# Order of the first weight and table transfers in a two-group diffusion trunk on eight cores

## The chip, the cores and the metric

The kernel runs on the eight cores of one Trainium2 chip. Each core has five engines that run their own instruction streams: TensorE (PE in the profile), VectorE (DVE), ScalarE (ACT), GpSimd (POOL) and SyncE (SP). They meet at semaphores. SyncE and GpSimd here also issue the transfers: what SyncE issues goes through the queue that the profile calls q1 hardware_dynamic, what GpSimd issues through q0 software_dynamic, and both are carried by the core's 16 DMA engines. The metric is device time in microseconds, of the slowest of the eight cores. Lower is better.

## What is computed

The reference is a trunk of two layers, with one set of weights for two kinds of tokens: context tokens of new requests (prompts) and noisy latent tokens. Layer 0 has a Hyena branch (gated long convolutions by Fourier transform) and a differential attention branch, layer 1 has grouped-query attention. Each layer normalises its input and modulates it with a shift, a scale and a gate that come from a product of the conditioning with `w_mod`:

```python
def adaln_in(x, g, mod):
    shift, scale, gate = jnp.split(mod[:, None, :], 3, axis=-1)
    return rms_norm(x, g) * (1 + scale) + shift, gate
...
hp, gate_p = adaln_in(xp, norm_g[layer], cond_ctx @ w_mod[layer] + b_mod[layer])
...
hy_u, hy_g, q, k, v, df_g = jnp.split(h @ w_in, EV_SPLITS, axis=-1)
u = short_conv(hy_u, conv_w, conv_b)
z, g1, g2 = jnp.split(u, 3, axis=-1)
for o, g in enumerate((g1, g2)):
    z = g * bidir_long_conv(z, filt[:, o, 0], filt[:, o, 1], skip[o])
```

There are 32 prompts of 256 tokens with a model width of 1024, and 4 latent requests of 1024 tokens. The filters `filt` come from a small network with sines, whose last weights are `hy_w3`.

## The kernel before

Cores with an odd number run the role "prompts", those with an even number the role "latents". A prompts core holds two groups of 1024 tokens, P and Q, each 8 tiles of 128 tokens by 1024 channels in float32, `x_of[g][:, t, :]`.

Every engine runs a program written out by hand, in order; nothing is reordered by a scheduler. Names such as `ld_x3` (a token tile has landed), `mb0` to `mb3` (first modulation weights) and `ld_inv` (inverse table) are semaphores.

The opening of the prompts program works like this.

- SyncE (`setup` of its program, line 1467 on) issues without any wait: the float identity, `vecB`, `zposP`, `w1s`, `vecA`, `w2s`, the skip row, `delta`, `lamrow` and the bf16 identity, then group P's tiles 0 to 3, the forward Fourier table `FfP`, tiles 4 to 7 and the inverse table `FinvP`, then the tiles of Q, each of which waits for one step of P's projection.
- GpSimd issues `w3b` (the last filter weights), the four pieces of the first modulation weights (`first_fill`, 1 MB each as written, converted from float32 to bf16 on the way), four blocks of `ev_w_in` (512 KB each as written, converted too), and then blocks that wait for the projection to free a buffer. The first of the four modulation pieces waits for token tile 2.
- ScalarE runs the sines and the windows, then for each token tile the square with a sum, a logarithm and an exponential, which give the tile's reciprocal root (L1605, L1679, L1682).
- VectorE makes the sine arguments, the filter taps, then scales tiles (L2092) and copies transposed tiles out of PSUM into `hT` (L2069).
- TensorE follows the list `FRONT`: filter steps "S", transposes of two tiles "X" (L716), the modulation products "M" (L697), after which "H" on VectorE and ScalarE applies shift and scale to `hT`. Then comes `conv` (L884), the projection for the Hyena branch, 16 column steps whose weights are the `ev_w_in` blocks.

```python
FRONT = [("S", 0), ("S", 1), ("S", 2), ("X", 0), ("X", 2), ("S", 4), ("X", 4), ("X", 6), ("S", 3), ("M", 0),
         ("M", 1), ("M", 2), ("M", 3), ("H", 0)]
```

"S", 3 forms half of the filter spectrum with the table `FfP` (L839, L843). The transposes go to two PSUM banks, so those of tiles 6 and 7 wait until VectorE has copied tiles 4 and 5 out. On VectorE the scalings of tiles 4 to 7 stand ahead of those copies. `FinvP` is read by `fft_p` (waits for `ld_inv`), behind the whole of `conv`.

Of the kernel before, what the change touches and what calls it, by code (L numbers as in the profile page):

```python
# [28 lines left out]
class Marks:  # L29
# [12 lines left out]
    def done(self, sem, key=None, by=1):  # L42

        self.count[sem] = self.count.get(sem, 0) + by
        if key is not None:
            self.points[sem, key] = self.count[sem]
        return self.sems[sem], by
# [70 lines left out]
def write_program(known):  # L118
# [4 lines left out]
    def din(name, shape, dt=F32):  # L123
        return nc.dram_tensor(name, list(shape), dt, kind="ExternalInput").ap()
# [32 lines left out]
    d_FfP = din("FfP", [128, 2, 512], BF16)  # L157
    d_FinvP = din("FinvP", [128, 4, 256], BF16)
# [10 lines left out]
    with ExitStack() as st:  # L169
# [32 lines left out]
        FfP = wide[:, 2048:3072].rearrange("p (a b) -> p a b", a=2)  # L202
        FinvP = wide[:, 3072:4096].rearrange("p (a b) -> p a b", a=4)
# [29 lines left out]
        def write_role(role, marks):  # L233

            done = marks.done
# [1087 lines left out]
            def gpsimd_program(gp):  # L1323
                pool = Line(gp, marks)
# [16 lines left out]
                    gp.dma_start(out=modw[j % nmw], in_=d_wlate[j]).then_inc(*done(f"mw{j % nmw}", j, 16))  # L1341

                def first_fill(f):
                    if role == "prompts" and f == 0:
                        pool.wait_ge("ld_x2", "P")
                    if role == "latents" and f >= 2:
                        pool.wait_ge("mod_pe", (0, 2 * (f - 2)))
                    gp.dma_start(out=first_w[f].rearrange("p (b kk) c -> p b (kk c)", b=2),
                                 in_=d_wmod[f].rearrange("b p x -> p b x")).then_inc(*done(f"mb{f}", "all", 16))
# [33 lines left out]
                for f in range(2):  # L1383
                    first_fill(f)
# [6 lines left out]
                for f in range(2, 4):  # L1391
                    first_fill(f)
# [62 lines left out]
            def sync_program(sy):  # L1455
# [11 lines left out]
                def setup():  # L1467
# [19 lines left out]
                    for g, d in (("S", d_xs), ("P", d_xp), ("Q", d_xp[NPS * LP:])):  # L1487
                        if g not in groups:
                            continue
                        for t in range(8):  # L1490
                            if g == "Q":
                                sp.wait_ge("conv_pe", ("P", t, 1))
                            sy.dma_start(out=x_of[g][:, t, :], in_=d[t * 128:(t + 1) * 128, :]).then_inc(
                                *done(f"ld_x{t}", g, 16))
                            if g == "P" and t in (3, 7):
                                for dst, src in (((FfP, d_FfP),) if t == 3 else ((FinvP, d_FinvP),)):
                                    sy.dma_start(out=dst, in_=src).then_inc(
                                        *done("ld_tab" if t == 3 else "ld_inv", "all", 16))
                    if role == "latents":
                        piece(d_FfS[3], 8)  # L1500

# [57 lines left out]
                def final():  # L1559
                    store(groups[-1])  # L1560
                    sp.wait_ge("yout", "all")
                    if role == "prompts":
                        for j in range(4):
                            sp.wait_ge(f"kout{j}", "end")
                        for j in range(4, 8):
                            sp.wait_ge(f"kout{j}", "end")

                setup()
                for g in groups:
                    if g == "S":  # L1570
# [1169 lines left out]
        role = nc.partition_id() % 2  # L2740
# [175 lines left out]
```

## Time and profile before

| What | us |
|---|---|
| Median of 3 runs | 800.7 (799.69 to 801.42) |
| Span of the profiled execution, slowest core (core 3) | 798.9 |
| Cores 1, 3, 5, 7 (prompts) | 795.1 to 798.9 |
| Cores 0, 2, 4, 6 (latents) | 746.7 to 753.0 |
| TensorE busy on core 3 | 689.8 (86%) |
| VectorE, ScalarE busy | 483.9 (61%), 440.3 (55%) |
| GpSimd busy | 113.8 (14%) |

The profile is one execution, seen from its slowest core, with times from that core's first instruction. The median of the runs is 1.8 us above the profiled span. The shares are means over stages of different kinds; the change is made in the first 60 us, so that stretch is read by itself. The profile gives for every transfer the time of its issue and the time from issue to landing, and for each stretch the packets that each queue moved.

### The profile page before, as it was taken

The page shows a single profiled execution, that of the slowest core. Times are in us where ns is not written, and L with a number is a line of the kernel's source. Part 1 is how long each engine was busy: PE and PEld are TensorE (multiplying, and loading weights), DVE is VectorE, ACT ScalarE, POOL GpSimd, SP SyncE. Part 2 cuts the span into 40 slices and gives each one's busy share as a digit, 9 for nine tenths or more (in the row PEclk, how much of TensorE's full clock was granted, in tenths as well). Part 3 has the DMA queues.
Part 4 walks back from the last instruction along what each step waited for, and adds up shares of the span by engine and source line. Part 5 has one row for each costly group of instructions (what it writes and reads, how often), then busy time and mean ns, then how long its engine had stood idle before and what let it go on. Part 6 is the DMA issues. An engine that isn't in the chain of part 4 may idle for free.

```text
span 798.9 us, 14621 instructions; the slowest of 8 cores (746.7 to 798.9 us)
## 1 busy us (share of the span) xinstructions
PE 689.8 (86%) x4852; PEld 399.6 (50%) x4852; DVE 483.9 (61%) x926; ACT 440.3 (55%) x932; POOL 113.8 (14%) x108
## 2 busy tenths in 40 slices
PE   2289999999859899999898879889897999898993
PEld 0144444466636654444576656535544654463551
DVE  4844767775448857758853388743543673561584
ACT  2525686523367655553532568469545548944552
POOL 2000100110034400101100324101005510000000
PEclk9999999999968999999999979999999999999997
DMA  7994843479470015715766430039543004375022
GB/s 231 184 178 125 215 84 54 81 126 184 126 119 2 2 17 91 131 27 80 132 118 153 113 68 1 1 57 184 129 85 53 2 1 82 75 178 196 1 107 108
DMA packets 36571, 77.98 MB, mean 98 GB/s; under 512 B 3753, under 2 KB 21835, under 8 KB 36236
## 3 DMA queue, kind: packets, MB, share of 16 engines
q0 software_dynamic: 16448, 45.88, 34.9%
q1 hardware_dynamic: 20044, 31.10, 11.5%
q8 instruction: 42, 0.69, 0.4%
q14 instruction: 37, 0.30, 0.1%
HBM read 101.87 MB, written 20.97 MB: 154 GB/s over the span
## 4 chain that ended last, share of the span: by engine, by line
PE 59%; DVE 17%; ACT 12%; issue 7%; DMA 3%; DVEq 0%; SPq 0%; ACTq 0%; POOLq 0%
PE pball L1016 13%; PE pball L884 13%; PE pball L1241 10%; PE pball L1107 8%; DVE sb_region L2283 4%; PE pball L1197 3%; ACT sb_region L1840 3%; ACT sb_region L1843 2%; DVE sb_region L2286 2%; PE pball L716 2%; PE pball L1139 2%; DMA sb_wbuf<-ev_w_in 2%; ACT sb_region L1877 2%; DVE sb_ring L2596 1%; ACT sb_region L1921 1%
## 5 line engine op out<-in xcount | busy, mean ns | idle before, releaser
L1921 ACT ACTIVATE sb_region<-pball 128x1024 bf16<-128x1024 f32 x64 | 63.3, 1015 | 35.8 <-PE pball L1139 35.6
L1016 PE MATMUL pball<-sb_hT,sb_wbuf 128*128 128x512 bf16 x320 | 73.6, 379 | 4.3 <-DMA sb_wbuf<-ev_w_in 2.9
L1016 PE MATMUL pball<-sb_region,sb_wbuf 128*128 128x512 bf16 x320 | 74.8, 383 | 2.8 <-DMA sb_wbuf<-ev_w_in 2.8
L2196 DVE SCALAR_TENSOR_TENSOR sb_region<-sb_region,sb_vA 128x1024 f32<-128x1024 f32 x24 | 30.8, 1285 | 34.1 <-ACT sb_region L1771 34.1
L1241 PE MATMUL pball<-sb_wide,sb_ybuf 128*128 128x256 bf16 (+1 forms) x256 | 49.0, 337 | 1.2 <-DVE sb_ybuf L2607 0.9
L1016 PEld LDWEIGHTS pball<-sb_hT,sb_wbuf 128*128 128x128 bf16 x320 | 30.4, 98 | 38.8 <-issue 5.2
L1016 PEld LDWEIGHTS pball<-sb_region,sb_wbuf 128*128 128x128 bf16 x320 | 30.7, 98 | 37.3 <-issue 3.9
L1197 PE MATMUL pball<-sb_region 128*128 128x130 bf16 x512 | 39.0, 234 | 11.4 <-DVE sb_ring L2576 10.2
L2283 DVE TENSOR_TENSOR sb_region<-sb_region,sb_spec 128x1024 bf16<-128x1024 bf16 x64 | 40.0, 687 | 12.8 <-ACT sb_region L1820 10.4
L1715 ACT ACTIVATE sb_ring<-sb_x 128x1024 bf16<-128x1024 f32 (+1 forms) x32 | 33.1, 1036 | 23.8 <-DVE sb_x L2646 18.6
L1862 ACT ACTIVATE sb_region<-pball 128x512 bf16<-128x512 f32 x40 | 23.1, 599 | 38.0 <-PE pball L1016 38.0
L2425 DVE CAST sb_region<-pball 128x256 bf16<-128x256 f32 x48 | 20.2, 423 | 38.1 <-ACT sb_ring L1911 25.6
L1197 PEld LDWEIGHTS pball<-sb_region 128*128 128x128 bf16 x512 | 33.6, 104 | 15.7 <-issue 15.0
L1771 ACT ACTIVATE sb_region<-sb_region,sb_vB,sb_vA 128x1024 f32<-128x1024 f32 x24 | 29.8, 1241 | 18.6 <-DVE sb_region L2203 18.0
L1765 ACT COPY sb_region<-pball 128x512 f32<-128x512 f32 x48 | 27.0, 576 | 22.8 <-PE pball L884 22.2
L716 PE MATMUL pball<-sb_ident_b,sb_region 128*128 128x128 bf16 x192 | 18.0, 256 | 21.5 <-DVE sb_region L2092 14.7
L2557 DVE RECIPROCAL sb_small<-pball 128x6 f32<-128x6 f32 x32 | 6.0, 188 | 49.7 <-PE pball L1197 49.7
L2646 DVE TENSOR_TENSOR sb_x<-pball,sb_x 128x512 f32<-128x512 f32 x52 | 35.5, 682 | 0.7 <-PE pball L1241 0.7
L1948 ACT ACTIVATE sb_region<-sb_ring,sb_small 128x128 bf16<-128x128 bf16 x64 | 24.9, 390 | 19.0 <-DVE sb_ring L2576 18.8
L1241 PE MATMUL pball<-sb_region,sb_ybuf 128*128 128x256 bf16 (+1 forms) x192 | 33.7, 325 | 0.0
L1911 ACT COPY sb_ring<-pball 128x256 f32<-128x256 f32 x48 | 17.7, 373 | 28.9 <-DMA ngv<-sb_ring 11.5
L1820 ACT CAST sb_region<-pball 128x1024 bf16<-128x1024 f32 x32 | 30.5, 1021 | 5.2 <-PE pball L983 4.1
(216 smaller groups left out, 1490.4 us busy)
## 6 DMA issues: line engine op xcount, KB each, us to landing
sb_wbuf<-ev_w_in POOLq DMA_DIRECT2D x20, 512.0 KB, 7.5
sb_x<-xp SPq DMA_DIRECT2D x16, 512.0 KB, 5.3
y_p<-sb_x SPq DMA_DIRECT2D x16, 512.0 KB, 3.3
sb_wbuf<-od_w_in POOLq DMA_DIRECT2D x14, 512.0 KB, 6.7
sb_ring<-ev_w_in POOLq DMA_DIRECT2D x12, 512.0 KB, 7.5
sb_x<-w_mod_first POOLq DMA_DIRECT2D x4, 1024.0 KB, 24.1
sb_modw<-w_mod_late POOLq DMA_DIRECT2D x8, 512.0 KB, 6.5
sb_ring<-w_mod_late POOLq DMA_DIRECT2D x8, 512.0 KB, 6.5
```

The source lines that it names most:

```text
L716: mm = te.transpose(pbh[bank][:, j * 128:(j + 1) * 128], xn[:, j * 128:(j + 1) * 128], ident_b[:])
L884: mm = te.matmul(pb[b], wb[:, kc, c2 * 128:(c2 + 1) * 128], xT[:, kc, tb * 512:(tb + 1) * 512], start=(kc == 0), stop=(kc == 7))
L1016: mm = te.matmul(pb[b], wb[:, kc, c2 * 128:(c2 + 1) * 128], HT(*a.tag)[:, kc, tb * 512:(tb + 1) * 512], start=(kc == 0), stop=(kc == 7))
L1107: mm = te.matmul(pb[b][:, 0:256], HT(g, l)[:, kc, n * 128:(n + 1) * 128], wb[:, kc, :], start=(kc == 0), stop=(kc == 7))
L1197: mm = te.matmul(pb[b][:, c:c + 130], E[e % 8][:, col:col + 128], a.Va[:, kt, kv, :], start=(u, b) not in opened, stop=last, skip_group_ch ...
L1241: mm = te.matmul(pb[b][:, c0 % 512:c0 % 512 + n], ybuf[:, kc, t * 128:(t + 1) * 128], w[:, kc, :], start=(kc == 0), stop=(kc == 7))
L1715: ac.activation(junk[:, c0:1024], x_of[g][:, t, c0:1024], AF.Square, accum_out=ss[:, t:t + 1]).then_inc(*done("ada_act", (g, l + 1, "sq", t)))
L1820: ac.copy(Xp[n % 2][c], pball[:, b * 512:(b + 2) * 512].rearrange("p (s c) -> p s c", s=2)).then_inc(*done("fft_act", (g, "x", o, sp, j, c)))
L1921: ac.activation(E[i % 8], pball[:, b * 512:(b + 2) * 512], AF.Exp, scale=a.scale).then_inc(*done("att_act", (a.tag, "E", i)))
L2196: ve.scalar_tensor_tensor(hy.U, rw[:, :, 0:hy.seglen], vA[:, 88 + cc:89 + cc], hy.U, ALU.mult, ALU.add).then_inc(*done("conv_dve", (g, "U1 ...
L2283: ve.tensor_tensor(p, x, kk, ALU.mult).then_inc(*done("fft_dve", (g, "prod", o, sp, j)))
L2646: ve.tensor_tensor(x_of[g][:, t, c], pb[b], x_of[g][:, t, c], ALU.add).then_inc(*done("wout_dve", (g, l, "x", t, i)))
```

## The change

In the prompts role, GpSimd no longer waits for token tile 2 ahead of the first modulation piece. SyncE no longer issues the inverse table behind P's tile 7; it issues it behind Q's tile 0. The latents role is unchanged.

```diff
                 def first_fill(f):
-                    if role == "prompts" and f == 0:
-                        pool.wait_ge("ld_x2", "P")
                     if role == "latents" and f >= 2:
                         pool.wait_ge("mod_pe", (0, 2 * (f - 2)))
...
-                            if g == "P" and t in (3, 7):
-                                for dst, src in (((FfP, d_FfP),) if t == 3 else ((FinvP, d_FinvP),)):
-                                    sy.dma_start(out=dst, in_=src).then_inc(
-                                        *done("ld_tab" if t == 3 else "ld_inv", "all", 16))
+                            if g == "P" and t == 3:
+                                sy.dma_start(out=FfP, in_=d_FfP).then_inc(*done("ld_tab", "all", 16))
+                            if g == "Q" and t == 0:
+                                sy.dma_start(out=FinvP, in_=d_FinvP).then_inc(*done("ld_inv", "all", 16))
```

GpSimd's order at the start of the prompts program, before. `sb_wide<-hy_w` is `w3b`, `sb_x<-w_mod_first` a modulation piece (its buffer is group Q's token memory), `sb_wbuf` and `sb_ring` are the weight buffers of the projection.

```order
L1382 DMA sb_wide<-hy_w 64x2048
L1348 DMA sb_x<-w_mod_first 128x2x2048 [waits ld_x2]
L1348 DMA sb_x<-w_mod_first 128x2x2048 x3
L1334 DMA sb_wbuf<-ev_w_in 128x2048 x2
L1334 DMA sb_ring<-ev_w_in 128x2048 x2
L1334 DMA sb_wbuf<-ev_w_in 128x2048 [waits conv_pe] x2
```

The same place now.

```order
L1380 DMA sb_wide<-hy_w 64x2048
L1346 DMA sb_x<-w_mod_first 128x2x2048 x4
L1334 DMA sb_wbuf<-ev_w_in 128x2048 x2
L1334 DMA sb_ring<-ev_w_in 128x2048 x2
L1334 DMA sb_wbuf<-ev_w_in 128x2048 [waits conv_pe] x2
```

The order is the same; one wait is gone, so that nine transfers are issued in a row with no wait ahead of them.

SyncE's order from the last small loads on, before.

```order
L1480 DMA sb_region<-delta 128x512
L1481 DMA sb_lamrow<-df_lambda 1x256
L1483 DMA sb_ident_b<-ident_bf 128x128
L1493 DMA sb_x<-xp 128x1024 x4
L1497 DMA sb_wide<-FfP 128x1024
L1493 DMA sb_x<-xp 128x1024 x4
L1497 DMA sb_wide<-FinvP 128x1024
L1493 DMA sb_x<-xp 128x1024 [waits conv_pe] x8
```

And now.

```order
L1478 DMA sb_region<-delta 128x512
L1479 DMA sb_lamrow<-df_lambda 1x256
L1481 DMA sb_ident_b<-ident_bf 128x128
L1491 DMA sb_x<-xp 128x1024 x4
L1494 DMA sb_wide<-FfP 128x1024
L1491 DMA sb_x<-xp 128x1024 x4
L1491 DMA sb_x<-xp 128x1024 [waits conv_pe]
L1496 DMA sb_wide<-FinvP 128x1024
L1491 DMA sb_x<-xp 128x1024 [waits conv_pe] x7
```

The inverse table has moved behind one tile that waits for the projection. All other transfers keep their places.

## Rows read from the trace of the kernel before

**Rows 1.** Spans of the cores, with the mean granted TensorE clock.

```profile
core 2: 749.2 us, clock 0.958
core 3: 798.9 us, clock 0.967
```

**Rows 2.** Chain that ended last, start us, us, what, 0 to 120.

```profile
4.03 4.08 DMA sb_w1s<-hy_w
```

**Rows 3.** Transfers by line: count, KB each, us from issue to landing.

```profile
sb_wide<-hy_w POOLq DMA_DIRECT2D x1, 256.0 KB, 4.6
...
sb_x<-xp SPq DMA_DIRECT2D x1, 512.0 KB, 17.4
...
sb_x<-w_mod_first POOLq DMA_DIRECT2D x1, 1024.0 KB, 32.3
```

**Rows 4.** Timeline of both issuing queues: start us, us; last row by tile.

```profile
3.14 0.65 POOL L1382 DMA_DIRECT2D sb_wide<-hy_w  x1 [2.45 <-issue]
...
11.76 0.43 SPq L1493 DMA_DIRECT2D sb_x<-xp  x1
...
15.02 2.90 POOL L1348 DMA_DIRECT2D sb_x<-w_mod_first  x4 [11.23 <-DMA sb_x<-xp]
...
61.49 31.41 SPq L1493 DMA_DIRECT2D sb_x<-xp  x8
...
L1348 POOL DMA_DIRECT2D sb_x<-w_mod_first x4: 728/732/741, 15.0 to 17.2; - x4
```

**Rows 5.** Timeline of ScalarE, VectorE and TensorE, 31 to 62 us.

```profile
31.91 1.04 ACT L1605 ACTIVATE sb_region<-sb_x 128x1024 bf16<-128x1024 f32 x1
...
33.52 0.20 ACT L1682 ACTIVATE sb_rs_P<-sb_rs_P 128x1 f32<-128x1 f32 x1
...
39.05 2.73 DVE L2092 TENSOR_SCALAR sb_region<-sb_x,sb_rs_P 128x1024 bf16<-128x1024 f32 x4
...
50.59 3.60 PE L697 MATMUL pball<-sb_sc,sb_x 128*128 128x2 bf16 x128
55.75 5.65 PE L884 MATMUL pball<-sb_hT,sb_wbuf 128*128 128x512 bf16 x16 [1.55 <-DVE sb_hT L2062]
```

**Rows 6.** Queues in 20 to 30 us: packets, MB, share of 16 engines.

```profile
q0 software_dynamic: 294, 1.14, 74.7%
q1 hardware_dynamic: 296, 0.88, 28.8%
```

**Rows 7.** The same on core 0 (latents), 14 to 26 us.

```profile
q0 software_dynamic: 418, 1.64, 86.7%
q1 hardware_dynamic: 424, 0.44, 15.9%
```

**Rows 8.** Queues on core 3, 8 to 15 us.

```profile
q1 hardware_dynamic: 824, 2.31, 99.4%
```

**Rows 9.** Queues on core 3, 0 to 6.5 us.

```profile
q0 software_dynamic: 60, 0.24, 24.9%
q1 hardware_dynamic: 311, 0.15, 8.5%
```

**Rows 10.** Queues on core 3, 0 to 62 us.

```profile
q0 software_dynamic: 1744, 6.55, 64.6%
q1 hardware_dynamic: 2332, 5.27, 26.6%
```

**Rows 11.** Queues on core 3, 60 to 62 us.

```profile
q0 software_dynamic: 14, 0.02, 6.6%
```

**Rows 12.** Busy time by stretch, with clock, DMA share and GB/s.

```profile
3.00:10.00 7.00, 1.94 (x4) 0.65 (x4) 1.28 (x9) 0.00 (x0) 0.65 (x1) 1.00 0.76 142
15.00:20.00 5.00, 1.86 (x4) 0.42 (x4) 3.95 (x11) 3.52 (x6) 4.98 (x8) 1.00 1.05 334
```

**Rows 13.** Queues on core 3, 19 to 20 us.

```profile
q0 software_dynamic: 9, 0.04, 40.4%
```

**Rows 14.** Queues on core 3, 0 to 8 us.

```profile
q1 hardware_dynamic: 666, 0.39, 20.1%
```

## The prediction, made before the change was run

> **What bounds the kernel now.** I read the spans of all cores first. The four cores that work on the prompts end at 795 to 799 us, the four on the latents at 747 to 753 us [rows 1]. The metric is the slowest core, so the opening of the prompts program counts, and a change there of less than 40 us on the latents side would not show.
>
> Next the chain that ended last, in order of time [rows 2]. In the first 56 us it holds one wait for a transfer, the load of `w1s`, 4.08 us that end at 8.1. After that it passes through VectorE and TensorE work without a transfer: scaling of the token tiles, their transposes, the filter spectrum, 3.60 us of modulation products at 50.59, then the first projection (`conv`) at 55.75 [rows 5], from where the chain is TensorE's own projection work until 118 us. So whatever delays 55.75 moves the rest; and what arrives earlier without being in this chain gives nothing.
>
> Then the landings, since the change moves transfers. Tile 7 of the tokens, issued at 11.76, takes 17.4 us and lands at 29.2; its square on ScalarE begins at 31.91. The fourth piece of modulation weights, issued at 17.2, takes 32.3 us and lands at 49.5 [rows 3, 4]. TensorE reaches the first modulation product at 50.59 with no idle time put down to a transfer [rows 5]. The wait of 11.23 us on GpSimd's queue [rows 4] is thus a wait that nobody on the chain inherits: even the last of the four pieces lands 1.1 us ahead of the first product, and it is only wanted for the last quarter of them.
>
> **What is removed.** The wait of 11.23 us. The four modulation fills (1 MB each as written) and the four `ev_w_in` fills behind them are issued some 11 us earlier. By the rows above, the gain on the chain is 0: TensorE comes to the modulation products at 50.59 because of the work ahead of them, in program order. Moving the inverse table behind the first tile of sequence group Q takes 256 KB out of the stretch; it is first wanted after the convolution projection, past 118 us, and SP gets to its new place at about 61.5 us [rows 4], so it lands some 50 us ahead of its use: 0. It stands ahead of seven Q tiles, each of which waits for its own step of the projection anyway and is squared in the second half of it: 0.
>
> **What is added.** The transfers of the two queues now overlap from the start, and this is the term that counts. In 20 to 30 us of before both queues had work: the GpSimd queue moved 294 packets, the SP queue 296 [rows 6]. On a latents core, where two of the same fills are issued ahead of most of SP's loads, 14 to 26 us shows 418 against 424, though SP's were mostly small there [rows 7]. So one packet of each queue goes by turns, whatever their sizes. The small packets pay for it: a turn with a weight packet costs 12 us x 16 engines / 421 = 0.456 us with small loads, and 10 x 16 / 295 = 0.54 us with token tiles, while the SP queue alone needs 7 x 16 / 824 = 0.136 us a packet [rows 8]. Here the Trainium skill agrees with the rows: "DMA: Bandwidth & Descriptors", section "Queues, rings and completion order", states that each engine goes round-robin between the queues it has work for, packet by packet.
>
> The count, per DMA engine. Up to 62 us the SP queue moves 2332 packets (the last of them well before), of them 311 by 6.5 us, just before `w3`, the one fill ahead of the weights, has landed (3.14 plus 4.6 us) [rows 3, 4, 9, 10]. Of the remaining 2021 the inverse table (128 rows and an end packet for each of 16 engines, 144) goes away: 1877, or 117 per engine. The nine transfers from tile 0 to tile 7, with the forward table, are 81 of these, the small loads ahead of them 36. GpSimd's queue has 1744 in all, 60 by then: 1684, or 105 per engine [rows 9, 10]. By turns: 36 x 0.456 = 16.4 us; then 69 turns with tiles, 69 x 0.54 = 37.3 us; then 12 SP packets alone, 1.6 us. From 6.5 us that ends at 61.8 us. Tile 7, now at 29.2, would land at about 62.
>
> Two checks bound this. First, total work: before, the last fill packets ran until about 60 us (14 packets in 60 to 62) [rows 11], and the engines were busy 0.76 of 3 to 10 us and about full in 20 to 30 us [rows 6, 12]. If mixing costs nothing, the stream ends some 0.6 us earlier for the table and up to 1.0 us for filled gaps: 58.5 to 59. Second, the start of the weight packets: before, the fills were issued from 15.02, but their packets begin only in 19 to 20 us, with 9 [rows 4, 13]. With the same 4.5 us after an issue at 3.8, SP has until 8.3 us alone; it then has 666 packets and some more done [rows 14], of 2188 without the table; that leaves 94 per engine, and 13 x 0.456 + 81 x 0.54 = 49.7 us gives 58.
>
> The Trainium skill ("SBUF — State Buffer", section "A bandwidth-pool intuition that's wrong (but worth ruling out)" and the box ahead of it) says that GpSimd can't write descriptors while VectorE holds their shared port. VectorE was busy 3.95 of those 5 us and 1.28 of 3 to 10 us [rows 12], so by this rule the lag of 4.5 us would not be there in the new place and the figure of 62 would hold, not 58.
>
> I take 61 us for tile 7, nearer the full count, since `w3`, issued at 3.14, has moved 60 packets by 6.5 [rows 4, 9]; bounds 58 and 62.
>
> From tile 7 to the projection the order of the engines is fixed, and rows give each step [rows 5]: square, read, logarithm, exponential on ScalarE 31.91 to 33.72, 1.8 us; scaling 0.75 us; from the end of the four scalings (39.05 + 2.73 = 41.78) through two copies, 16 transposes, the spectrum, the modulation products and the shift to 55.75, 14.0 us. VectorE scales all of tiles 4 to 7 ahead of the copies that free the banks for the transposes of 6 and 7, so none of these 14 us can start before tile 7. Sum 16.6 us. The old landing left 55.75 - 16.6 - 29.2 = 10 us of slack, so the limit is a landing at 39.2 us. With 61: the projection starts at 77.6, **21.8 us later**. With 58 it is 18.8, with 62 it is 22.8.
>
> Does another thing become later still? Tile 3 would land near 42; the filter work of VectorE behind it (about 8 us from 31 to 39 before) is over by 54, ahead of tile 7. The small loads end near 23 us, which delays `w1s`, `vecA`, `w2s` and the sines, but all of that stands ahead of the first tile. They hide behind the tiles. The weights of the projection land by 62, ahead of 77. Behind 118 us the order is as before and everything is relative to the projection, so I let the delay pass through whole.
>
> **Rivals.**
> A, the forecast: turns from the start, +19 to +23 us: 819.5 to 823.7.
> B, SP's loads are served first. For it: from 15 us until some point in 19 to 20 us SP's backlog ran alone, with fills issued. If this was a rule of the queues and not a lag of descriptors, tile 7 lands by about 21 and nothing is late. It decides at 39.2 us: below it the time is 800.7, not slower. Against it: the equal counts on both kinds of core. One more reading gives this time: the Trainium skill, same DMA page, "Rules for kernel authors", advises to issue a DMA early, compute, and wait late, which by itself would make an early request free; the rows show other loads in the way.
> C, in between: small SP packets slip through two for one. Then 117 SP packets pass beside 58 fills: 58 x 0.41 + 117 x 0.15 = 41 us, tile 7 at 48, +9 us: 810. The row with small loads speaks against it, 418 against 424.
> D, the change gives what it was meant to: faster. The products would have to be waiting for weights; the chain has no such wait. With no row to price it, I put it at under 2 us.
>
> **How the numbers follow.** The profiled run has a span of 798.9, the median is 800.7; I add the delay to the median: 800.7 + 21.8 = 822.5. Chances: A 0.78, C 0.08, B 0.07, a worse case (fills ahead of their turn, later transfers caught in a bad place) 0.04, D 0.03. The range: A with its bounds and 3 us for later waits on transfers that may shift, 815 to 827; I stretch the low end to 811 for part of C. A difference within 0.2% (1.6 us) is about what a measurement of this kernel can't tell from none. Slower 0.90, same 0.07, faster 0.03.
>
> **What would show it.** Right: about equal packets of both queues from 7 us on; tile 0 landing near 28 instead of 12; the square of tile 7 begins around 61 with ScalarE waiting for `xp`; the `conv` projection near 77; modulation weights landed long before TensorE asks. Wrong: if tile 7 lands before 39, or if the projection starts late but the later stages shorten their waits on transfers.

## The result, and the profile after

The change makes the kernel slower: 1.0206 times the time before, with a 95% interval of 1.0174 to 1.0238. On 800.7 us that is 16.5 us, between 14 and 19. Some executions of either kernel fall into a slower state in which a die shows a lower granted clock; of the runs outside it, which alone are compared, two of the changed kernel took 817.83 and 818.61 us, and four of before took 799.69 to 801.42, 17.5 us less by the plain means. The forecast was 822.5 us, in a range of 811 to 827. The profiled execution has a span of 817.0 us, against 798.9 before: 18.1 us more.

Two of the spans of the cores after, with the mean granted clock; they answer to [rows 1]:

```profile
core 2: 748.9 us, clock 0.957
core 3: 817.0 us, clock 0.966
```

The latents cores did not move (749.2 us before, 748.9 after on core 2), nor did the granted clock. The 18 us belong to the prompts role.

The chain that ended last, after, core 3, in order of time (start us, us, what); it answers to [rows 2]:

```profile
12.96 46.76 DMA sb_x<-xp
...
73.23 3.40 PE pball L697 x128
78.17 5.74 PE pball L884 x16
```

Before, the opening of this chain was VectorE and TensorE work behind one small load. Now one transfer of a token tile fills it, 46.76 us that end at 59.72 (12.96 + 46.76). It is tile 6, whose square on ScalarE begins at 59.80 and is followed at once by that of tile 7. Tile 7's own transfer, issued at 17.1 as the last one, is a row by itself:

```profile
sb_x<-xp SPq DMA_DIRECT2D x1, 512.0 KB, 43.9
```

It lands at 61.0 where it landed at 29.2 before [rows 3, 4].

The queues of core 3 after, each line packets, MB and share of the 16 DMA engines. First 8 to 15 us, where before SyncE's queue was alone with 824 packets [rows 8]; then 20 to 30 us, as [rows 6]; then 58 to 60 us; then 0 to 62 us, as [rows 10]:

```profile
q0 software_dynamic: 332, 1.29, 91.8%
q1 hardware_dynamic: 311, 0.26, 15.8%
...
q0 software_dynamic: 274, 1.05, 71.6%
q1 hardware_dynamic: 285, 0.86, 28.5%
...
q1 hardware_dynamic: 141, 0.48, 60.1%
q0 software_dynamic: 2, 0.00, 1.0%
...
q0 software_dynamic: 1744, 6.55, 65.3%
q1 hardware_dynamic: 2188, 5.01, 26.1%
```

From 8 us to about 56 us both queues move nearly the same number of packets, whatever those carry (278 against 275 in 30 to 40 us, 332 against 328 in 40 to 50). Only as GpSimd's queue runs empty does SyncE's get ahead, 137 packets against 50 in 56 to 58 us, and that is 3 to 5 us ahead of tile 7's landing. The totals are those counted ahead: 1744 packets again, and 2332 less 144 for the table.

Timeline of core 3 after (start us, us, engine, line, operation, in brackets the idle time ahead and what ended it); it answers to [rows 4, 5]:

```profile
3.79 2.91 POOL L1346 DMA_DIRECT2D sb_x<-w_mod_first  x4
...
29.00 1.06 ACT L1603 ACTIVATE sb_region<-sb_x 128x1024 bf16<-128x1024 f32 x1 [7.04 <-DMA sb_x<-xp]
...
61.53 1.04 ACT L1603 ACTIVATE sb_region<-sb_x 128x1024 bf16<-128x1024 f32 x1
...
73.02 3.60 PE L697 MATMUL pball<-sb_sc,sb_x 128*128 128x2 bf16 x128
...
78.17 5.74 PE L884 MATMUL pball<-sb_hT,sb_wbuf 128*128 128x512 bf16 x16 [1.55 <-DVE sb_hT L2060]
```

The squares shown are those of tiles 0 and 7; that of tile 3 begins at 44.45. Tile 7 was squared at 31.91 before [rows 5] and is at 61.53 now, 29.6 us later; the first 7.2 us of this went into slack, time that the fixed order of the engines had left between that square and the work behind it, and 22.4 us reach the projection. ScalarE is idle 26.6 us in this stretch, in 7 waits for `xp`. The first modulation weights are issued at 3.79, and TensorE asks for them at 73.02.

How the 22.4 us fare behind the projection, on core 3, by rows of TensorE in the two chains:

| Work of TensorE | before | after | later by |
|---|---|---|---|
| first `conv` projection, P | 55.75 | 78.17 | 22.4 |
| start of layer 0's attention projection (L997, x16) | 141.83 | 164.18 | 22.4 |
| a step of it ahead of a wait for weights (L1016, x8) | 191.29 | 213.64 | 22.4 |
| the next such step, behind that wait (L1016, x8) | 201.84 | 221.47 | 19.6 |
| output projection of P (L1241, first products) | 241.94 | 258.62 | 16.7 |
| Q's attention projection (L997, x16) | 373.73 | 390.12 | 16.4 |
| layer 1 (L1016, x128) | 573.79 | 590.47 | 16.7 |
| end of span | 798.9 | 817.0 | 18.1 |

So the delay stays whole for 135 us and then shrinks at two waits for weights. The first is 7.92 us of transfer from 193.69 on in the chain of before. Its end, and the second wait from issue to use, in the timeline of before:

```profile
201.84 1.89 PE L1016 MATMUL pball<-sb_hT,sb_wbuf 128*128 128x512 bf16 x8 [2.87 <-DMA sb_wbuf<-ev_w_in]
...
221.69 0.89 POOL L1353 DMA_DIRECT2D sb_hT<-ev_w_out  x1 [23.61 <-PE pball L1107]
...
233.14 2.29 DVE L2638 TENSOR_TENSOR sb_hT<-sb_hT,sb_gate_bc 128x2048 bf16<-128x2048 bf16 x1 [2.78 <-DMA sb_hT<-ev_w_out]
```

After, the step at 221.47 has no wait in front:

```profile
221.47 1.89 PE L1016 MATMUL pball<-sb_hT,sb_wbuf 128*128 128x512 bf16 x8
```

and the second is in the chain:

```profile
241.32 8.86 DMA sb_hT<-ev_w_out
```

Before, TensorE waited 2.87 us for the projection's weights; now they are there. The output weights took 11.3 us from issue to landing before and take 8.9 now. The granted clock falls to between 0.5 and 0.9 in this stretch of both kernels, but from the landing to the first output products it is 8.9 us before and 8.4 after, so at most 0.5 us of what comes back can be the clock's. What adds the last 1.4 us between layer 1 and the end is open.

### The profile page after: what moved, and what is told of

Same layout as the page of the kernel before. It is cut to its first block, busy times and chain, and to the rows that moved or that the text cites. A ratio compares the mean times of both kernels' runs of the same rounds, so it can differ in the third digit from the quotient of the medians.

```text
span 817.0 us, 14620 instructions; the slowest of 8 cores (747.1 to 817.0 us)
## 1 busy us (share of the span) xinstructions
PE 691.9 (85%) x4852; PEld 399.8 (49%) x4852; DVE 484.3 (59%) x926; ACT 441.4 (54%) x932; POOL 113.8 (14%) x108
## 4 chain that ended last, share of the span: by engine, by line
PE 56%; DVE 14%; ACT 12%; DMA 9%; issue 6%; SPq 1%; DVEq 0%; ACTq 0%; POOLq 0%
PE pball L1016 13%; PE pball L1241 11%; PE pball L884 10%; PE pball L1107 8%; DMA sb_x<-xp 6%; DVE sb_region L2281 4%; PE pball L1197 3%; ACT sb_region L1838 3%; ACT sb_region L1841 2%; DVE sb_region L2284 2%; PE pball L716 2%; PE pball L1139 2%; ACT sb_region L1875 2%; DMA sb_region<-ev_w_out 1%; PE pball L1148 1%
## 5 line engine op out<-in xcount | busy, mean ns | idle before, releaser
L1016 PE MATMUL pball<-sb_region,sb_wbuf 128*128 128x512 bf16 x320 | 75.2, 385 | 3.0 <-DMA sb_wbuf<-ev_w_in 3.0
L1016 PE MATMUL pball<-sb_hT,sb_wbuf 128*128 128x512 bf16 x320 | 73.6, 379 | 1.6 <-DVE sb_gate_bc L2627 1.4
L1241 PE MATMUL pball<-sb_wide,sb_ybuf 128*128 128x256 bf16 (+1 forms) x256 | 49.2, 338 | 1.2 <-DVE sb_ybuf L2605 0.9
L1016 PEld LDWEIGHTS pball<-sb_region,sb_wbuf 128*128 128x128 bf16 x320 | 30.8, 99 | 37.9 <-issue 4.8
L1016 PEld LDWEIGHTS pball<-sb_hT,sb_wbuf 128*128 128x128 bf16 x320 | 30.3, 98 | 36.1 <-issue 2.5
L1763 ACT COPY sb_region<-pball 128x512 f32<-128x512 f32 x48 | 27.0, 577 | 22.5 <-PE pball L884 21.9
L716 PEld LDWEIGHTS pball<-sb_ident_b,sb_region 128*128 128x128 bf16 x192 | 14.7, 116 | 48.8 <-issue 48.3
L1334 POOL DMA_DIRECT2D sb_wbuf<-ev_w_in x20 | 10.8, 542 | 177.7 <-PE pball L884 128.2
```

What stands on the lines that cost most here:

```text
L716: mm = te.transpose(pbh[bank][:, j * 128:(j + 1) * 128], xn[:, j * 128:(j + 1) * 128], ident_b[:])
L1016: mm = te.matmul(pb[b], wb[:, kc, c2 * 128:(c2 + 1) * 128], HT(*a.tag)[:, kc, tb * 512:(tb + 1) * 512], start=(kc == 0), stop=(kc == 7))
L1241: mm = te.matmul(pb[b][:, c0 % 512:c0 % 512 + n], ybuf[:, kc, t * 128:(t + 1) * 128], w[:, kc, :], start=(kc == 0), stop=(kc == 7))
```

## The experiments

All ratios are against the kernel before on the same chip, with 95% intervals. The edits touch the prompts role only; each profile, where nothing else is said, is of its slowest core, and line numbers shift a little with each edit.

**1. Only the table moved.** The wait is put back into the changed kernel:

```diff
                 def first_fill(f):
+                    if role == "prompts" and f == 0:
+                        pool.wait_ge("ld_x2", "P")
```

> The changed kernel with the wait for token tile 2 put back, the inverse table still behind Q's tile 0. Theory (turns): the whole loss comes from the fills that now take turns with the token tiles, so with the wait back tile 7 lands at 28 to 29.5 us, the projection starts at 55.5 to 56, and the time is that of before within 0.2%. Rival (table): if the moved table costs something, in the projection or at the transform that reads it, part of the loss of about 16 to 18 us stays; then the projection still starts near 55.7 but the time is 2 us or more above before.

Measured: 0.9998 [0.9974, 1.0022]; the projection starts at 55.84 on core 3. Moving the inverse table costs and gives nothing that these runs can tell.

**2. Only the wait removed.** The table is put back behind tile 7 of P:

```diff
-                            if g == "Q" and t == 0:
+                            if g == "P" and t == 7:
                                 sy.dma_start(out=FinvP, in_=d_FinvP).then_inc(*done("ld_inv", "all", 16))
```

> The changed kernel with the inverse table back behind tile 7, the wait still gone. Theory (turns): the table is queued behind tile 7, so tile 7 lands at 59 to 61 us as in the changed kernel, the projection starts at 77.5 to 79, and the time is 16 to 18 us above before. Rival (table): if moving it made part of the loss, the time falls by that part; if its 144 packets still matter, the fills end later by less than 1 us and nothing waits for them.

Measured: 1.0218 [1.0153, 1.0284]. Timeline, core 7:

```profile
59.52 1.04 ACT L1603 ACTIVATE sb_region<-sb_x 128x1024 bf16<-128x1024 f32 x1
...
76.17 4.06 PE L884 MATMUL pball<-sb_hT,sb_wbuf 128*128 128x512 bf16 x9 [1.56 <-DVE sb_hT L2060]
```

The interval contains that of the change, so the removed wait alone accounts for the whole loss. From tile 7's square to the projection it is 16.65 us, as in the changed kernel (78.17 - 61.53 = 16.64).

**3. How many pieces may go early.** In the changed kernel the first pieces go at once and the rest behind tile 2: two at once, then one at once, where the condition reads `f == 1`.

```diff
                 def first_fill(f):
+                    if role == "prompts" and f == 2:
+                        pool.wait_ge("ld_x2", "P")
```

> Two modulation pieces are requested at once, the other two and the projection's first weights behind token tile 2. Theory (turns), per engine: the 34 packets of two pieces are used up against the 36 packets of the small loads, by about 22 us, tiles 0 to 2 then come alone at 0.136 us a packet and land by about 26. From there it depends on the time from the issue to the first fill packet: with 4.5 us, as in the kernel before, SP moves 33 packets alone and tile 7 lands near 42, 3 us past its limit of 39.2, so the projection starts near 58.5 and the time is 2 to 3 us above before; with 1 us, tile 7 lands near 52 and the time is 10 to 13 us above. Rival (all or nothing: any early request costs the whole): projection near 78, 16 to 18 us above.

> One modulation piece at once, the rest behind token tile 2. Theory (turns): its 17 packets per engine are used up against small loads by 14 us, tile 2 lands near 19.5; with a lag of 4.5 us from issue to first packet tile 7 lands near 35, inside the limit of 39.2, and the time is that of before within 0.2%; with a lag of 1 us it lands near 46 and the time is 5 to 7 us above. Rival (all or nothing): 16 to 18 us above.

Measured: two early 1.0040 [1.0018, 1.0062], one early 1.0006 [0.9985, 1.0028]. Timeline with two early, core 7:

```profile
26.75 1.43 POOL L1348 DMA_DIRECT2D sb_x<-w_mod_first  x2 [21.50 <-DMA sb_x<-xp]
...
43.62 1.06 ACT L1605 ACTIVATE sb_region<-sb_x 128x1024 bf16<-128x1024 f32 x1 [3.15 <-DMA sb_x<-xp]
...
60.28 5.72 PE L884 MATMUL pball<-sb_hT,sb_wbuf 128*128 128x512 bf16 x16 [1.56 <-DVE sb_hT L2062]
```

Timeline with one early, core 1:

```profile
20.59 2.16 POOL L1348 DMA_DIRECT2D sb_x<-w_mod_first  x3 [16.08 <-DMA sb_x<-xp]
...
37.42 1.06 ACT L1605 ACTIVATE sb_region<-sb_x 128x1024 bf16<-128x1024 f32 x1 [3.17 <-DMA sb_x<-xp]
...
56.00 6.19 PE L884 MATMUL pball<-sb_hT,sb_wbuf 128*128 128x512 bf16 x16 [1.55 <-DVE sb_hT L2062]
```

These two show the slack. With one piece early, on core 1, tile 7's square is 5.5 us later than before and the projection 0.1 us (55.94 on core 1 before). With two, on core 7, it is 11.7 us later and the projection 4.5 us (55.81 on core 7 before). The limit forecast for tile 7 was 39.2 us. The square at 37.42 lies below it and costs nothing that a run can tell; the one at 43.62 lies 4.4 us above it and costs 4.5 (60.28 - 43.62 = 16.66 again). The other three prompts cores of that kernel begin the square at 42.37 to 43.30 and start the projection at 56.38 to 57.28, only 0.7 to 1.3 us later than before: TensorE was at its faster pace there, of which more below.

Queues with two early, core 7, in 26 to 30 and in 32 to 33 us:

```profile
q1 hardware_dynamic: 403, 1.21, 99.8%
...
q0 software_dynamic: 26, 0.11, 76.4%
q1 hardware_dynamic: 29, 0.10, 35.1%
```

The second pair was issued from 26.75, and its packets come in numbers only from 31 us on (1 in 30 to 31, 6 in 31 to 32): the lag of some 4.5 us seen before [rows 4, 13] is there again. In those 4.5 us SyncE's queue runs nearly alone.

**4. The wait moved further back,** from tile 2 to tile 7, so that no weight packet runs beside the prompts' tiles.

```diff
                 def first_fill(f):
+                    if role == "prompts" and f == 0:
+                        pool.wait_ge("ld_x7", "P")
```

> The modulation pieces wait for tile 7 instead of having no wait; the table stays moved. Theory (turns): SP's queue has the opening for itself at 0.136 us a packet, tile 7 lands near 20 instead of 59.7, the fills begin after it and end near 60, the last modulation piece lands near 46, ahead of 50.6, so the projection starts at 55.7 and the time is that of before within 0.2%. Rival (weights late): if the modulation weights or the first projection weights are then last, the projection starts later by that, 1 to 6 us.

Measured: 0.9997 [0.9979, 1.0015]. Timeline, core 1:

```profile
23.63 2.90 POOL L1348 DMA_DIRECT2D sb_x<-w_mod_first  x4 [19.74 <-DMA sb_x<-xp]
...
31.81 1.04 ACT L1605 ACTIVATE sb_region<-sb_x 128x1024 bf16<-128x1024 f32 x1
...
55.68 5.69 PE L884 MATMUL pball<-sb_hT,sb_wbuf 128*128 128x512 bf16 x16 [1.55 <-DVE sb_hT L2062]
```

With nothing in their way all tiles are there by 23.6 us, and the last square is at 31.81, as before (31.91): it waits for the squares and the filter work ahead of it on ScalarE, not for the tile. Earlier tiles give nothing either. The wait in the kernel before may stand anywhere from tile 2 to tile 7 as far as whole runs can tell, but at tile 7 the weights have no margin left: on core 7 TensorE waits 2.95 us for the fourth piece, and on cores 3, 5 and 7 the projection starts 0.3 to 1.4 us later than before. There the rival expectation came true in part.

This kernel also bears on the lag. The pieces are issued when SyncE's queue is empty. Queues in 25 to 26 us, then busy time of TensorE, its weight loads, VectorE, ScalarE and GpSimd, with granted clock, DMA share and GB/s, in 24 to 28 us, both on core 1:

```profile
q0 software_dynamic: 13, 0.05, 65.0%
...
24.00:28.00 4.00, 0.77 (x8) 0.80 (x9) 3.90 (x7) 3.24 (x10) 4.00 (x7) 1.00 0.63 89
```

The first packets come 1 to 2 us after the issue on all four prompts cores (on core 1 none by 25.0, 6 by 25.5), although VectorE is busy 3.90 of these 4 us. So a busy VectorE alone does not make the lag of 4.5 us. On core 0 of the kernel before, the lag is there in 37.16 to 41 us, with SyncE's queue full and VectorE busy 3.01 of 37 to 42 us.

**5. Turns by packet, or shares by bytes?** In the changed kernel each modulation piece is loaded as two transfers of half the columns, so each packet carries half:

```diff
-                    gp.dma_start(out=first_w[f].rearrange("p (b kk) c -> p b (kk c)", b=2),
-                                 in_=d_wmod[f].rearrange("b p x -> p b x")).then_inc(*done(f"mb{f}", "all", 16))
+                    for h in range(2 if role == "prompts" else 1):
+                        n = 1024 if role == "prompts" else 2048
+                        gp.dma_start(out=first_w[f].rearrange("p (b kk) c -> p b (kk c)", b=2)[:, :, h * n:h * n + n],
+                                     in_=d_wmod[f].rearrange("b p x -> p b x")[:, :, h * n:h * n + n]).then_inc(
+                            *done(f"mb{f}", "all", 16))
```

> The changed kernel, each modulation piece requested as two transfers of half the columns, so the same bytes in packets of half the size (twice as many). Theory (turns by packet): a token packet now waits for half as long a fill packet, a turn costs about 0.27 us with small loads and 0.34 with tiles, tile 7 lands near 44, the projection starts near 61, and the time is 4 to 6 us above before. Rival (the engines share by bytes or by time): tile 7 stays near 60 and the time 16 to 18 us above before.

Measured: 1.0121 [1.0090, 1.0152]. Queues on core 3 in 20 to 30 and 40 to 50 us:

```profile
q0 software_dynamic: 449, 0.86, 55.0%
q1 hardware_dynamic: 452, 1.54, 49.1%
...
q0 software_dynamic: 473, 1.17, 78.7%
q1 hardware_dynamic: 208, 0.75, 24.6%
```

Timeline of the same core:

```profile
55.52 1.06 ACT L1606 ACTIVATE sb_region<-sb_x 128x1024 bf16<-128x1024 f32 x1 [0.72 <-DMA sb_x<-xp]
...
69.72 5.00 PE L884 MATMUL pball<-sb_hT,sb_wbuf 128*128 128x512 bf16 x16 [1.56 <-DVE sb_hT L2063]
```

**6. Late opening without any moved transfer.** The kernel before, with 50 small fills of an unused tile on VectorE, each waiting for the one ahead, in front of the scaling of tile 4:

```diff
+        idle = sb("idle", [128, 256], F32)
...
                         elif what == "X" and g == "P":
+                            for i in range(50 if k == 4 else 0):
+                                if i:
+                                    dve.wait_ge("filt_dve", ("idle", i - 1))
+                                ve.memset(idle[:], 0.0).then_inc(*done("filt_dve", ("idle", i)))
                             for t in (k, k + 1):
```

> The kernel before, with a chain of 50 VectorE fills of an otherwise unused 128x256 buffer ahead of the scaling of tile 4 (they add nothing to the result): an opening that is about 20 us longer although no transfer is moved before the projection. Background: the changed kernel starts its projection 22.4 us late on the profiled core but its span is only 18.1 us longer; 2.7 us come back at a wait for projection weights near 200 us and 3.4 us around the load of the output weights near 240 us; two early pieces cost 4.5 us at the projection and about 3 at the end. Theory (phase): these loads run beside the transfers of the latents cores, and a later start meets a quieter time whatever its cause; then this kernel gives back 3 to 6 us too. Rival (order): what comes back is due to the changed order of transfers in the opening; then the end is as late as the projection, within 1 us.

An earlier form, with 40 fills of a buffer of twice the size, did not fit into SBUF and gave no result.

Measured: 1.0253 [1.0236, 1.0270]. On core 3 the projection starts 22.5 us later than before (78.23), nearly as in the change (78.17). Its chain and the timeline of TensorE there:

```profile
216.77 5.33 DMA sb_wbuf<-ev_w_in
```

```profile
222.34 1.89 PE L1017 MATMUL pball<-sb_hT,sb_wbuf 128*128 128x512 bf16 x8 [0.28 <-DMA sb_wbuf<-ev_w_in]
...
259.99 1.72 PE L1242 MATMUL pball<-sb_wide,sb_ybuf 128*128 128x256 bf16 x8
```

There the delay is 222.34 - 201.84 = 20.5 us, and at the output projection 259.99 - 241.94 = 18.05 us. The same two waits for weights give back 4.4 us, though the opening's transfers are those of before. So the delay shrinks because P's layer 0 now asks for its weights some 20 us later, and not because of anything in the opening's queues. All four prompts cores, profiled executions:

| Cores 1, 3, 5, 7, mean | projection starts | later by | span | later by |
|---|---|---|---|---|
| before | 55.77 | | 796.6 | |
| changed kernel | 77.10 | 21.3 | 815.7 | 19.1 |
| only the wait removed | 75.19 | 19.4 | 814.3 | 17.7 |
| opening delayed by VectorE | 78.33 | 22.6 | 817.7 | 21.1 |

By these means the give-back is 2.2, 1.7 and 1.5 us, smaller than core 3's 4.3 and than the size expected. It differs from core to core, and core 7 of this experiment even adds 2.2 us at a wait of 13.49 us for weights of layer 1.

One profile of before is a small base, though, and the other profiles give a better one. Four kernels start the projection on time (before, and those of experiment 1, of one piece early and of experiment 4), three start it some 20 us late:

| Prompts cores, mean (lowest to highest) | 16 on time | 12 late |
|---|---|---|
| wait for projection weights near 200 or 220 us | 2.0 (1.2 to 2.9) | 0.5 (0 to 2.3) |
| first projection to first output products | 185.3 (183.1 to 187.2) | 181.9 (180.4 to 184.5) |
| first output products to the end | 556.8 (554.9 to 560.1) | 557.1 (555.3 to 559.4) |

So about 3.4 us come back, 1.5 of them at the first wait, and all of them ahead of the output projection; behind it the late kernels take as long as the others. The return is shown, with and without moved transfers, and its size to within about 1 us. Why the loads are quicker later is not shown.

**7. What would make early weights worth something?** In the last three kernels the work behind the tiles is changed. First, the kernel before with 16 products whose result is not used, in the stretch where TensorE waits for tile 4 to be scaled:

```diff
                         if what == "S":
                             filter_step(k)
+                            if k == 4:
+                                claim(1)
+                                for _ in range(16):
+                                    te.matmul(pb[1], ident_b[:], xn_of("P", 0, 0)[:, 0:512], start=True, stop=True)
```

> The kernel before, with 16 more TensorE products of 128x128 by 128x512 between the second set of filter taps and the transposes of tiles 4 and 5, where TensorE is idle for 6.4 us (their result is not used). In the opening a 512-column product takes 0.43 us, from 60 us on 0.22 us, with a granted clock of 1.00 in both. Theory (TensorE speeds up after steady work): if these products make the fast rate begin earlier, the spectrum (6.4 us) and the first projection steps (about 4 us at the slow rate) shrink, the projection starts 2 to 4 us earlier, and the time is 3 to 6 us below before. Rival: the rate does not change or falls back before the spectrum, and the time is that of before or up to 1 us above.

Measured: 0.9972 [0.9953, 0.9991]. TensorE, core 7:

```profile
33.35 6.12 PE L728 MATMUL pball<-sb_region,sb_ident_b 128*128 128x512 bf16 x16
...
44.70 1.04 PE L843 MATMUL pball<-sb_region,sb_wide 128*128 128x512 bf16 x4
...
52.71 4.97 PE L888 MATMUL pball<-sb_hT,sb_wbuf 128*128 128x512 bf16 x16 [2.41 <-DVE sb_hT L2066]
```

The same spectrum product, four in a row, before:

```profile
46.56 1.89 PE L839 MATMUL pball<-sb_region,sb_wide 128*128 128x512 bf16 x4
```

With the idle time filled, four products take 1.04 us instead of 1.89. Two such products take 0.60 and 1.03 us, so 512 columns take 0.22 instead of 0.43 us, the paces of 2.4 and 1.2 GHz, while the granted clock is given as 1.00 in both. The projection starts 3.1 us earlier than on that core before (55.81). This kernel has the lowest ratio of the study, 0.3% below the one before, a little less than expected, and it owes nothing to transfers.

All four prompts cores have the faster pace here and none in the kernel before. But it also comes by itself: one core each of experiments 1 and 4 and of one piece early shows it without any unused product, and so does core 1 of the changed kernel, where core 3 shows the slower one:

```profile
69.39 1.04 PE L839 MATMUL pball<-sb_region,sb_wide 128*128 128x512 bf16 x4
...
68.99 1.89 PE L839 MATMUL pball<-sb_region,sb_wide 128*128 128x512 bf16 x4
```

Second, the wait kept and the table moved, the modulation products moved ahead to where their weights land, among the transposes; third, the same with 10 and 5 unused products behind products 0 and 3. The first part of the cut is in both, the second in the third kernel only.

```diff
-                FRONT = [("S", 0), ("S", 1), ("S", 2), ("X", 0), ("X", 2), ("S", 4), ("X", 4), ("X", 6), ("S", 3), ("M", 0),
-                         ("M", 1), ("M", 2), ("M", 3), ("H", 0)]
+                FRONT = [("S", 0), ("S", 1), ("S", 2), ("X", 0), ("X", 2), ("S", 4), ("M", 0), ("M", 1), ("X", 4), ("X", 6),
+                         ("M", 2), ("S", 3), ("M", 3), ("H", 0)]
...
                         elif what == "M":
                             first_mods(k, k % 2)
+                            warm = {0: 10, 3: 5}.get(k, 0)
+                            if warm:
+                                claim(1 - k % 2)
+                            for _ in range(warm):
+                                te.matmul(pb[1 - k % 2], ident_b[:], xn_of("P", 0, 0)[:, 0:512], start=True, stop=True)
```

> The kernel before with the inverse table moved (which costs nothing) and the modulation products placed as their weights land, the requests unchanged: products 0 and 1 in TensorE's idle time before the transposes of tile 4, product 2 ahead of the spectrum, product 3 behind it. Theory: two products of 0.9 us leave the chain and the shift does not start earlier, so the projection starts 1.5 to 2 us earlier, near 54, and the time is 1 to 2 us below before, about what can be told from none. Rival: TensorE waits for the weights of product 1, which land near 37, or VectorE's two additions for them hold up the filter work, and nothing is gained or 1 us is lost. This asks whether an earlier landing of the modulation weights is worth anything at all: if product 3 waits for its weights near 49.5, it would be worth up to the gap that then opens.

> The same order, with 10 unused products of 512 columns between modulation products 0 and 1 and 5 behind product 3, to keep TensorE at the rate of 0.22 us per 512 columns. With 16 such products alone the projection started at 52.71 instead of 55.75 and the ratio was 0.9972. Theory: the spectrum takes 3.4 instead of 6.4 us, product 3 then waits for its weights until 49.5, the projection starts at 51.5 to 52.5 and its first steps run at the fast rate; 4 to 6 us below before. Rival: ten products are too few or are followed by too much light work, the rate stays at 0.43 us, and the result is that of the order alone.

Measured: 0.9985 [0.9969, 1.0000] and 0.9981 [0.9965, 0.9998]. TensorE in the second kernel, core 5:

```profile
35.61 0.99 PE L697 MATMUL pball<-sb_sc,sb_x 128*128 128x2 bf16 x32 [1.11 <-DMA sb_x<-w_mod_first]
...
...
54.31 6.46 PE L884 MATMUL pball<-sb_hT,sb_wbuf 128*128 128x512 bf16 x16 [1.56 <-DVE sb_hT L2062]
```

The projection starts 1.3 us earlier than on that core before (55.57); the interval reaches 1, so a gain is not certain. The one wait for modulation weights that an order which asks early can show is 1.11 us, and it lies in front of transposes that wait for VectorE anyway. So even then weights requested sooner have next to nothing to give. In the third kernel the spectrum stayed slow:

```profile
47.49 1.89 PE L844 MATMUL pball<-sb_region,sb_wide 128*128 128x512 bf16 x4
```

Ten products end at 38, two us short of the next transposes. Those at 40.01 were still faster (1.47 us for 16, against 1.86 before), those at 42.59 no longer (1.86). The spectrum stayed slow and the ratio is that of the order alone, as the rival expectation had it.

## Why the prediction was right, and the step that was not

**The removed wait has no heir: right.** Nothing on the chain had waited for the modulation weights, and having them early gave nothing: the weights are issued at 3.79 and first wanted at 73.02. The table moved alone gives 0.9998, and an order built to profit from early weights shows one wait of 1.11 us.

**The queues take turns by packet: right.** 332 against 311, 274 against 285 packets after, 449 against 452 with halved packets. This rules out B, by which tile 7 lands by 21 us and the time is unchanged, and C, by which it lands at 48 us and the time is 810. That a DMA should be issued early and waited for late (the Trainium skill, "DMA: Bandwidth & Descriptors", section "Rules for kernel authors"), taken alone, would give B's 800.7 us; the measured 818 disagrees, since here the earlier request took turns from transfers that were wanted sooner.

**Tile 7 at 61 us: right,** 61.0 in the trace. Parts of the count were off and in part cancelled. A turn with small loads took 7 x 16 / 332 = 0.34 us in 8 to 15 us where 0.456 was used, some 4 us less over 36 turns; a turn with tiles took 160 / 285 = 0.56 us in 20 to 30 us where 0.54 was used, some 1 us more over 69. The rest lies at the end, where 58 to 60 us shows the engines busy only 60.1%. So the landing was hit partly by luck. Tiles 0 and 3 were squared at 29.00 and 44.45, beside landings forecast near 28 and 42.

**No lag in the new place: right, but the reason given does not carry it.** After, 136 packets of GpSimd's queue had passed by 8 us, with VectorE busy 1.15 of 3 to 10 us. With two pieces held back the lag of 4.5 us returned for them. The Trainium skill ("SBUF — State Buffer", section "A bandwidth-pool intuition that's wrong (but worth ruling out)") lays such a lag to VectorE's hold on a shared port; this agrees with both rows. It does not agree with experiment 4, where packets came 1 to 2 us after the issue with VectorE busy 3.90 of 4 us and SyncE's queue empty, unless none of that work held the port, which the trace does not say. Wherever the lag of 4.5 us was seen, SyncE's queue was full. That this is its cause fits every row read here, but no run changed it by itself.

**From tile 7 to the projection, 16.6 us: right at the slower pace of TensorE,** 16.64 to 16.67 us from the square on nine of sixteen prompts cores in four kernels with late tiles. On the other seven, core 1 of the changed kernel among them, four products of the spectrum took 1.04 instead of 1.89 us and the path took 13.98 to 14.20 us. The sum had no term for this. The forecast let the square begin at the landing; it came 0.5 us behind it, since ScalarE was at tile 6. Forecast 77.6, measured 78.17 on core 3 and 77.10 as the mean of four cores.

**"I let the delay pass through whole": this step failed.** It is the term of the sum that was sized wrong, at nothing given back. Of the 22.4 us at the projection on core 3, 16.7 are left at 258 us and 18.1 at the end; by the ratio of whole runs the loss is 16.5 us. Against the sixteen cores that start on time, the twelve late ones give back 3.4 us in the mean, all of it ahead of the output projection. The prediction had named this as a sign of being wrong: that the later stages shorten their waits on transfers. What comes back comes back at two waits for weights that stood in the trace of before, at 193.69 and 221.69; the prediction read nothing of the chain behind 118 us. The sixth experiment gives the same return of 4.4 us by the same two rows of the same core, with a late opening of another cause. Why these loads are shorter some 20 us later is argued only. The latents cores are not late, so the loads meet them at other work: on core 0 of the kernel before, GpSimd's queue moved 291 packets in 230 to 240 us and 11 in 240 to 250, and core 3 loaded the output weights from 221.7 to 233 before and from 241.3 to 250.2 after. No run moved the latents cores alone.

**Sign and range: right.** The range of 811 to 827 holds the 818. The 3 us set aside for later waits are close to the 3.4 that came back in the mean, and less than the 4.3 on core 3. The range's first low end, 815, is 1.5 us below what 819.5 less 3 gives; the stretch to 811 covers it.

## What to carry to other kernels

A transfer issued early isn't free when another queue has loads that are wanted sooner: where two queues share the engines by packets, count the packets ahead of each deadline, not the bytes. A wait on an issuing queue can be there to keep others' turns free; before it is removed, ask who waits for what it holds back, and if the answer is nobody, leave it. And follow a delay through the later waits on transfers, since work that runs late can find its own loads quicker, as here, or slower.

## What the runs showed that was not expected

SyncE's own issuing stalled. Before, the last of its eight tiles was issued at 11.76 [rows 4]; after, they go out as this row says (the tile's view of `sb_x`, shortest, median and longest issue in ns, then the stretch in us):

```profile
L1491 SPq DMA_DIRECT2D sb_x<-xp x8: 429/466/5182, 7.3 to 17.1; - x8
```

One issue took 5.18 us while packets of GpSimd's queue took every second turn. It cost nothing here, as far as the counts show: SyncE's queue kept its turns.

TensorE's pace in the spectrum differs from core to core of one execution of one program, 1.04 or 1.89 us for the same four products, with a granted clock of 1.00 in both. It alone moves the projection by some 2.6 us (14.0 against 16.65 us from tile 7's square), so a projection start is only to be compared between cores of the same pace. With 16 unused products in the 6.4 us of idle time ahead of tile 4's transposes all four prompts cores had the faster pace; with 10 there, none had.
